# The last down projection of an MLP in four column parts instead of three, and its output tiles in another order

### What is the reference?

```python
def rmsnorm(x, w):
    xf = x.astype(jnp.float32)
    r = lax.rsqrt(jnp.mean(xf * xf, axis=-1, keepdims=True) + RMS_EPS)
    return (xf * r).astype(x.dtype) * w
...
    h = rmsnorm(x, ffn_norm_w)
    return x + jnp.square(jax.nn.relu(h @ w_up)) @ w_down      # D_MODEL 2048, D_FF 8192
...
    y_prompt = rmsnorm(xp, final_norm_w)
    y_sample = rmsnorm(xs, final_norm_w)
```

### What was edited?

The last double group's columns are split in four parts, 640 to 1040, 0 to 256, 256 to 512 and 512 to 640, in this order, and the tiles go in the order 5, 6, 7, 8, 0, 1, 2, 3, 4. Tables say after which (part, block) a tile's work stands: `TILE_AFTER` on TensorE, `TILE_LATER` on VectorE, which for eight of the nine tiles is four groups later than on TensorE. One tile stands behind the last group, where three stood before. Buffers (`yss`, `ytok`) go by the tile's place in the order.

```diff
--- before.py
+++ after.py
@@ -13,8 +13,11 @@
 PARTS_OWN = [(0, 348), (348, 348), (696, 344)]
 PARTS_Q = [(0, 352), (352, 352), (704, 336)]
 PARTS_PRE = [(0, 512), (512, 512)]
-PARTS_LAST = [(0, 384), (384, 384), (768, 272)]
-TILES_LAST = [(0, 1, 2), (3, 4, 5), (6, 7, 8)]
+PARTS_LAST = [(640, 400), (0, 256), (256, 256), (512, 128)]
+TILES_LAST = [5, 6, 7, 8, 0, 1, 2, 3, 4]
+PART_OF_TILE = {5: 0, 6: 0, 7: 0, 8: 0, 0: 1, 1: 1, 2: 2, 3: 2, 4: 3}
+TILE_AFTER = {(1, 3): 5, (1, 7): 6, (1, 11): 7, (1, 15): 8, (2, 5): 0, (2, 10): 1, (3, 0): 2, (3, 7): 3, (3, 15): 4}
+TILE_LATER = {(2, 3): 8, (1, 7): 5, (1, 11): 6, (1, 15): 7, (2, 9): 0, (2, 14): 1, (3, 4): 2, (3, 11): 3, (3, 15): 4}
 
 C_GQ, C_GK, C_GV, C_GG, C_GLR, C_AQ, C_AK, C_AV = 0, 512, 1024, 2048, 3072, 3088, 4112, 5136
 SCALE = 128 ** -0.5
@@ -1062,10 +1065,8 @@
                 for p, part in enumerate(PARTS_LAST):
                     for dc in range(16):
                         pe_down(e, gg, dc, p, part, 2)
-                        if p and dc in (5, 10, 15):
-                            pe_tile(e, TILES_LAST[p - 1][dc // 5 - 1])
-        for ti in TILES_LAST[2]:
-            pe_tile(e, ti)
+                        if (p, dc) in TILE_AFTER:
+                            pe_tile(e, TILE_AFTER[p, dc])
 
     def pe_down(e, gg, dc, p, part, hp):
         c0, n = part
@@ -1083,7 +1084,7 @@
             ps = PS.take(e, ("y", ti, q4), S["y"].at(ti, q4))
             for s in range(4):
                 kc = q4 * 4 + s
-                e.wait_ge(*S["x2"].at(7, kc, ti // 3))
+                e.wait_ge(*S["x2"].at(7, kc, PART_OF_TILE[ti]))
                 ins = e.o.transpose(ps[0:m, s * 128:(s + 1) * 128], x1T[:, kc, ti * 128:ti * 128 + m], identf[:])
             ins.then_inc(*S["full"].hit("y", ti, q4))
 
@@ -1359,13 +1360,14 @@
                     e.o.activation(out=HT[g % 2][:, fc, c0:c0 + n], in_=rl[k % 3][:, 0:n], func=AF.Square).then_inc(*S["hb"].hit(g, fc, p))
 
     def act_tile(e, ti):
-        m, ss = 128 if ti < 8 else 16, yss[ti % 2]
+        n = TILES_LAST.index(ti)
+        m, ss = 128 if ti < 8 else 16, yss[n % 2]
         for q4 in range(4):
             e.wait_ge(*S["full"].at("y", ti, q4))
-            if q4 == 0 and ti >= 2:
-                e.wait_ge(*S["y"].at(ti - 2, 3))
-            if ti or q4 >= 2:
-                e.wait_ge(*S["yr"].at("sq", *((ti, q4 - 2) if q4 >= 2 else (ti - 1, q4 + 2))))
+            if q4 == 0 and n >= 2:
+                e.wait_ge(*S["y"].at(TILES_LAST[n - 2], 3))
+            if n or q4 >= 2:
+                e.wait_ge(*S["yr"].at("sq", *((ti, q4 - 2) if q4 >= 2 else (TILES_LAST[n - 1], q4 + 2))))
             e.o.activation(out=ysq[q4 % 2][0:m, :], in_=PS.f32("y", ti, q4)[0:m, :], func=AF.Square, accum_out=ss[0:m, q4:q4 + 1]).then_inc(*S["yr"].hit("sq", ti, q4))
         e.wait_ge(*S["y"].at("v", ti))
         e.o.activation(out=ss[0:m, 5:6], in_=ss[0:m, 4:5], func=AF.Ln, scale=1.0 / 2048, bias=epsb[0:m, 0:1]).then_inc(*S["yr"].hit("ln", ti))
@@ -1384,7 +1386,7 @@
         act_attn_finish(e)
         act_wout(e)
         act_mlp(e)
-        for ti in range(9):
+        for ti in TILES_LAST:
             act_tile(e, ti)
 
 
@@ -1744,10 +1746,8 @@
                 for p, part in enumerate(PARTS_LAST):
                     for dc in range(16):
                         dve_down(e, gg, dc, p, part, 2)
-                        if p and dc in (5, 10, 15):
-                            dve_tile(e, TILES_LAST[p - 1][dc // 5 - 1])
-        for ti in TILES_LAST[2]:
-            dve_tile(e, ti)
+                        if (p, dc) in TILE_LATER:
+                            dve_tile(e, TILE_LATER[p, dc])
 
     def dve_down(e, g, dc, p, part, xp):
         c0, n = part
@@ -1757,18 +1757,19 @@
         e.o.tensor_add(out=x1T[:, dc, c0:c0 + n], in0=x1T[:, dc, c0:c0 + n], in1=PS.f32("dn", g, dc, p)[:, 0:n]).then_inc(*S["x2"].hit(g, dc, p))
 
     def dve_tile(e, ti):
-        m, ss = 128 if ti < 8 else 16, yss[ti % 2]
+        n = TILES_LAST.index(ti)
+        m, ss = 128 if ti < 8 else 16, yss[n % 2]
         e.wait_ge(*S["yr"].at("sq", ti, 3))
-        if ti >= 2:
-            e.wait_ge(*S["yr"].at("ln", ti - 2))
+        if n >= 2:
+            e.wait_ge(*S["yr"].at("ln", TILES_LAST[n - 2]))
         e.o.tensor_reduce(out=ss[0:m, 4:5], in_=ss[0:m, 0:4], axis=AX.X, op=ALU.add).then_inc(*S["y"].hit("v", ti))
         e.wait_ge(*S["yr"].at(ti))
         e.wait_ge(*S["d_fin"].at())
-        if ti >= 3:
-            e.wait_ge(*S[f"d_y{ti % 3}"].at(ti - 3))
+        if n >= 3:
+            e.wait_ge(*S[f"d_y{n % 3}"].at(TILES_LAST[n - 3]))
         for q4 in range(4):
             c = slice(q4 * 512, (q4 + 1) * 512)
-            e.o.scalar_tensor_tensor(out=ytok[ti % 3][0:m, c], in0=PS.f32("y", ti, q4)[0:m, :], scalar=ss[0:m, 6:7], in1=finB[0:m, c],
+            e.o.scalar_tensor_tensor(out=ytok[n % 3][0:m, c], in0=PS.f32("y", ti, q4)[0:m, :], scalar=ss[0:m, 6:7], in1=finB[0:m, c],
                                      op0=ALU.mult, op1=ALU.mult).then_inc(*S["y"].hit(ti, q4))
 
     def vector_program(o):
@@ -2135,12 +2136,12 @@
             e.o.dma_start(out=xres[dc % 2][:], in_=xo_d[dc * 128:(dc + 1) * 128, :]).then_inc(*S[f"d_xr{dc % 2}"].hit(dc))
         e.wait_ge(*S["full"].at("up", 15, 3, 2))
         e.o.dma_start(out=finB[:], in_=fin_d).then_inc(*S["d_fin"].hit())
-        for ti in range(9):
+        for n, ti in enumerate(TILES_LAST):
             e.wait_ge(*S["y"].at(ti, 3))
             if ti < 8:
-                e.o.dma_start(out=y_o[ti * 128:(ti + 1) * 128, :], in_=ytok[ti % 3][:]).then_inc(*S[f"d_y{ti % 3}"].hit(ti))
+                e.o.dma_start(out=y_o[ti * 128:(ti + 1) * 128, :], in_=ytok[n % 3][:]).then_inc(*S[f"d_y{n % 3}"].hit(ti))
             else:
-                e.o.dma_start(out=ys_o[:, :], in_=ytok[ti % 3][0:16, :]).then_inc(*S[f"d_y{ti % 3}"].hit(ti))
+                e.o.dma_start(out=ys_o[:, :], in_=ytok[n % 3][0:16, :]).then_inc(*S[f"d_y{n % 3}"].hit(ti))
         loads_done(e, ["d_xc0", "d_xc1", "d_xc2", "d_xc3", "d_xc4", "d_xc5", "d_xc6", "d_xc7", "d_hs", "d_hr", "d_ko0", "d_ko1", "d_ko2", "d_ko3", "d_ko4", "d_ko5", "d_vt0", "d_vt1", "d_vt2", "d_vt3", "d_vt4", "d_vt5", "d_vt6", "d_co", "d_kT", "d_q0", "d_q1", "d_qsd",
                        "d_kvst0", "d_kvst1", "d_Qb0", "d_Qb1", "d_Qb2", "d_Qb3", "d_s00", "d_s01", "d_so0", "d_so1", "d_gst",
                        "d_c0", "d_c1", "d_c2", "d_ak0", "d_ak1", "d_aq0", "d_aq1", "d_vg0", "d_vg1", "d_vg2", "d_xr0", "d_xr1", "d_fin", "d_y0", "d_y1", "d_y2"])
```

### Where does the old version spend its time?

The page is one execution under the profiler, slowest core; times in us unless marked ns, Lnnn a source line. Parts: engine busy times, 40 slices in busy tenths (PEclk is TensorE's granted clock), DMA queues, the critical chain, the costliest instruction groups (busy, mean ns, idle before and its releaser), DMA issues.

```text
span 2096.5 us, 36383 instructions; the slowest of 8 cores (2074.8 to 2096.5 us)
## 1 busy us (share of the span) xinstructions
PE 1963.3 (94%) x13820; PEld 1197.4 (57%) x13820; DVE 885.7 (42%) x1324; ACT 509.7 (24%) x952; POOL 363.6 (17%) x349
## 2 busy tenths in 40 slices
PE   5989999998799999986799999999999999999997
PEld 2444444444356454656666666666666666666666
DVE  5166365156577331345654233333323242423236
ACT  3213320236533100557711201101010102010114
POOL 0000241104414110128866200000000000000000
PEclk9999999999899999989999999999999999999999
DMA  9987556855655986428466745344351516262404
GB/s 228 228 201 234 170 142 123 142 132 136 151 113 83 167 131 155 121 42 260 131 137 161 132 77 95 68 81 82 58 104 29 108 27 121 41 121 41 81 21 164
DMA packets 102984, 253.60 MB, mean 121 GB/s; under 512 B 41904, under 2 KB 49984, under 8 KB 94864
## 3 DMA queue, kind: packets, MB, share of 16 engines
q0 software_dynamic: 29040, 136.39, 37.6%
q1 hardware_dynamic: 73488, 114.84, 17.2%
q10 hardware_dynamic: 288, 0.05, 0.0%
HBM read 349.01 MB, written 38.63 MB: 185 GB/s over the span
## 4 chain that ended last, share of the span: by engine, by line
PE 74%; DMA 8%; DVE 8%; issue 4%; ACT 4%; SPq 2%; POOL 1%; DVEq 0%; ACTq 0%; POOLq 0%
PE ps L1053 22%; PE ps L1077 21%; PE ps L626 10%; PE ps L634 8%; PE ps L1017 5%; PE ps L963 3%; DMA xs_x<-xo 2%; DMA xt_x<-xr 1%; DMA v_own<-koutx_k 1%; DVE qst_t L1526 1%; DVE lan_p L1559 1%; DMA Wt_n<-wflat 1%; DMA akT_a<-kscr 1%; DMA kscr<-kvst_t 1%; DVE prod_t L1457 1%
## 5 line engine op out<-in xcount | busy, mean ns | idle before, releaser
L1077 PE MATMUL ps<-HT_m,wd_m 128*128 128x348 bf16 (+3 forms) x3072 | 453.7, 310 | 0.3 <-ACT HT_m L1359 0.3
L1053 PE MATMUL ps<-A_n,wu_m 128*128 128x348 bf16 (+1 forms) x3072 | 452.9, 310 | 0.0
L1053 PEld LDWEIGHTS ps<-A_n,wu_m 128*128 128x128 bf16 x3072 | 300.2, 98 | 151.2
L1077 PEld LDWEIGHTS ps<-HT_m,wd_m 128*128 128x128 bf16 x3072 | 299.9, 98 | 151.6 <-issue 0.6
L626 PE MATMUL ps<-A_n,Wt_n 128*128 128x348 bf16 (+4 forms) x1536 | 280.0, 343 | 20.9 <-ACT koutx_k L1190 6.3
L1757 DVE TENSOR_TENSOR x1T_o<-x1T_o,ps 128x348 f32<-128x348 f32 (+3 forms) x384 | 196.0, 515 | 238.5 <-PE ps L1077 238.5
L1359 ACT ACTIVATE HT_m<-rl_o 128x348 bf16<-128x348 f32 (+1 forms) x192 | 94.2, 492 | 744.1 <-DVE rl_o L1737 744.1
L1737 DVE SCALAR_TENSOR_TENSOR rl_o<-ps,rBo_n 128x348 f32<-128x348 f32 (+1 forms) x192 | 99.3, 519 | 349.7 <-PE ps L1053 344.1
L626 PEld LDWEIGHTS ps<-A_n,Wt_n 128*128 128x128 bf16 x1536 | 153.1, 102 | 132.8 <-issue 34.0
L634 PE MATMUL ps<-Wt_n,A_n 128*128 128x512 bf16 x912 | 206.5, 385 | 5.5 <-DMA Wt_n<-wflat 2.6
L634 PEld LDWEIGHTS ps<-Wt_n,A_n 128*128 128x128 bf16 x912 | 88.6, 99 | 111.1 <-issue 12.5
(11 more groups left out here) (319 smaller groups left out, 1939.3 us busy)
## 6 DMA issues: line engine op xcount, KB each, us to landing
wu_m<-wu_flat POOLq DMA_DIRECT2D x16, 2048.0 KB, 13.3
wd_m<-w_down POOLq DMA_DIRECT2D x16, 2048.0 KB, 23.7
Wt_n<-wflat POOLq DMA_DIRECT2D x26, 1024.0 KB, 16.0
xc_n<-xT SPq DMA_DIRECT2D x28, 512.0 KB, 5.3
xs_x<-xT SPq DMA_DIRECT2D x17, 512.0 KB, 9.1
xt_x<-xr POOLq DMA_DIRECT2D x11, 768.0 KB, 10.2
xres_o<-xo SPq DMA_DIRECT2D x16, 520.0 KB, 5.2
wo_o<-wo_flat POOLq DMA_DIRECT2D x8, 1024.0 KB, 11.3
```

The costliest lines, as they stand in the source:

```text
L1053: ins = e.o.matmul(ps[:, 0:n], lhsT=ub[:, kc, fc * 128:(fc + 1) * 128], rhs=A[:, kc, c0:c0 + n], start=kc == 0, stop=kc == 15)
L1077: ins = e.o.matmul(ps[:, 0:n], lhsT=wd[g % 2][:, fc, dc * 128:(dc + 1) * 128], rhs=HT[g % 2][:, fc, c0:c0 + n], start=f8 == 0, stop=f8 == 7)
```

### What were the times without the change?

| | |
|---|---|
| time, median of 3 (lowest to highest) | 2115.3 us (2112.98 to 2115.58) |
| the profiled execution's own time | 2098.0 us |
| span of its slowest core, core 1 | 2096.5 us |
| PE / DVE / ACT busy share of the span | 94% / 42% / 24% |
| last double group's down matmuls begin | 2009.9 us |
| last down matmul ends (chain of waits) | 2075.9 us |
| PE busy, 2048 to 2055 / 2055 to 2080 / 2080 to 2097 us | 7.00 of 7 / 24.36 of 25 / 4.90 of 17 us |
| granted TensorE clock, 1980 to 2080 us | 1.00 |
| store of a 128-token tile, issue to landing (median) | 3.8 us |

### Faster or slower?

Run time went up by 1.3%.

| | before | after |
|---|---|---|
| median time | 2115.4 us | 2141.9 us |
| ratio, 95% interval | | 1.0126, 1.0083 to 1.0170 |
| last stage (first down matmul of the last double group to the end), cores 0 to 7 | 86.5 to 86.6 us | 111.5 to 113.0 us |
| of it, up to the last down matmul, slowest core | 65.9 us | 102.0 us |
| of it, the tail behind it, slowest core | 20.6 us | 11.0 us |

The kernel became 26.5 us slower, and the stage that the change touches grew by 25.0 to 26.4 us, depending on the core. The ratio leaves out executions in which a die was disturbed.

A forecast was written before the change was run, and what follows sets the result against it. The last stage was taken as PE's time up to the last projection matmul, then the tail. Terms -9.8 + 3.5 + 5.7 + 21 made +20.4 us, taken as +19 for slack: 2134 us, range 2125 to 2141.

The forecast's parts named there:

- narrow matmuls: Four column parts in the last stage: 128 columns can't beat the 98 ns weight load, so +5.7 us.
- a deduction of 1.4 us for slack: Slack between projection groups should absorb part of the waiting, so +19 us was taken instead of the summed +20.4.
- The tail: After the last projection matmul: two of three tiles removed, so 20.6 us becomes 10.8, -9.8 us.
- Tiles of transposes ahead of the last matmul: On PE before the tail: two more tiles of transposes at 1.75 us each, +3.5 us.
- Waits at the banks: PE waits for a tile's first PSUM bank: five times 2.3 us, three times 3.2 with slower transposes, 21 us.

### Why was the prediction wrong?

The prediction was slower, +19 us, 2134 us with a range up to 2141; measured were 2141.9, +26.5. Direction and main cause were right. The steps that failed: TensorE's lower clock behind the waits, about 7 us, was not in the sum at all; the tiles moved ahead of the last matmul were counted as two and are three; the narrow matmuls were priced 5 us too high; and a deduction of 1.4 us for slack did not hold.

**Main cause, shown.** VectorE's work on a finished tile stands four projection groups later than TensorE's transposes. The ring of eight PSUM banks allows exactly those four groups beside the tile's four banks, so PE reaches the tile's first bank just before VectorE starts on the tile. In the trace of the changed kernel PE waits eight times, 2.2 to 2.6 us each, 18.7 us, and the granted clock in that stretch is 0.89 instead of 1.00. With VectorE's work put back to TensorE's place alone, all else as changed, the last stage took 88.0 us instead of 113.0 and the kernel was at 0.9998 of the time before (0.9969 to 1.0028). With the setback alone, put into the kernel before, the time rose by 0.8% (0.61 to 1.0).

**The tail, forecast at -9.8 us:** 20.6 became 11.0, -9.6. The size was right, the count of tiles was not: the tail before had four tiles, one of them the 16-token tile at the end, and three went. Scalings in it began 3.64 us apart (2079.94 and 2083.58), so three tiles are 10.9 us; from the start of the last scaling to the end it is 5.6 us before (2090.86 to 2096.5) and 6.9 after (2132.50 to 2139.4), where the last tile is a full one.

**Tiles of transposes ahead of the last matmul, forecast as two at 1.75 us, +3.5:** the price was right, 16 transposes take 1.75 us at full clock, but three tiles moved there, +5.2. This term was 1.7 us too small.

**Waits at the banks, forecast at about 2.3 us each:** measured 2.2 to 2.6 us each. Right in place, number and size: 21 us were forecast, of them 18.4 in idle time, where 18.7 were measured, and 2.6 for transposes at the scaling's pace. The further step, that slack between groups would absorb 1.4 us of it, failed: nothing was absorbed, since PE got to the bank first all eight times.

**Narrow matmuls, forecast at +5.7 us because 128 columns could not go faster than the 98 ns of a weight load:** this step failed. In the changed kernel the chain of waits has

```profile
2121.84 1.80 PE ps L1078 x32
```

that is 56 ns a matmul, and the weight loads of the same stretch follow each other at 59 ns:

```profile
2121.57 1.88 PEld L1078 LDWEIGHTS ps<-HT_m,wd_m 128*128 128x128 bf16 x32
```

The 98 ns in the table of groups are the mean duration of one load, and loads overlap; a duration is not a rate. With 170 ns a matmul at 400 columns (with the setback taken out, the 128 of them and four groups of 256 columns took 25.26 us, and such four groups 3.51), 110 at 256 (3.51 us for 32) and 56 at 128, the four parts take 128 x (170 + 110 + 110 + 56) ns = 57.1 us against 56.4 before: +0.7, not +5.7. The Trainium skill, "TensorE: Matmul & The Clock Gate", "Back-to-back issue gap", gives N / 2.4 + 2.5 ns for the isolated gap, 56 ns at 128 columns, and about 81 ns as the sustained figure; this trace agrees with the first.

**TensorE's clock, not in the forecast at all:** this is the largest error, and without it the time would have stayed inside the range. On core 5, the slowest, the granted clock fell after five of the eight waits, while in the kernel before PE had no gap in that stretch. With the setback cut from four groups to two, the waits were 0.5 to 1.4 us and the clock stayed at 1.00; the instructions are the same, and PE was busy with them for 50.2 us from the first tile's transposes to the last down matmul, where in the changed kernel it was busy for 57.2. That is 7 us for the clock, about a quarter of the whole loss. With the setback taken out PE was busy for 48.5 us; the 1.7 us between that and 50.2 are not the clock, which was 1.00 in both. The same page of the Trainium skill, "A second HAM failure mode: psum-queue depth-cycling", says of another kernel, with matmuls of 512 columns, that short idle moments of PE between groups that cycle through PSUM banks made the clock swing between its two levels; the trace agrees, 0.54 to 1.00 in the windows of this stage.

The stage grew by 26.4 us on the slowest cores. The sum by what was measured, in us: tail -9.6, transposes of three tiles +5.2, columns +0.7, PE idle +19.1 (19.4 for 0.3 by the windows, of it 18.7 in the eight waits), clock +7.1, and what is left of PE's busy time, +3.9. That last term was not separated by a run of its own; the rows show transposes and 128-column groups spaced by the scaling of the bank that they wait for (2.6 us for 16 transposes instead of 1.75, 0.66 us a group instead of 0.45), of which the forecast had 2.6. Part of this is luck: the 5 us too much for the weight load hid two thirds of the 7 us missing for the clock, so the total looks better than the reasoning was.

**Where the gain of the shorter tail went.** Even without the setback the new order gains nothing: 9.6 us less in the tail, 11.1 more ahead of it (77.0 for 65.9). Of those, 5.2 are the three tiles' transposes, 0.7 the columns and 2.5 the two waits in the 128-column part. The remaining 2.7 fit the pace at which banks come free, which no run separates.

### What carries over to other kernels?

Where several kinds of work share one ring of buffers, count the takers between a buffer's taking and its next use: the engine that frees it must start on it at least its own latency before the last of them, and delaying that work "until the producer is busy" up to the full depth of the ring turns all of the latency into a wait. Long waits on TensorE also have to be priced with the clock behind them: here 18.7 us of waits of 2.2 to 2.6 us each cost another 7 us, while waits of 0.5 to 1.4 us cost nothing in clock. And moving work from a tail into the stream gives back only the difference: a tile in the tail cost 3.6 us (two scalings began at 2079.94 and 2083.58), and a tile in the stream 1.75 us of PE plus whatever its banks hold up. Count from the code which tiles stand behind the last group: here one placed "after block 15" of the last part was already there.

### What did the hardware show unexpectedly?

Eight waits of nearly the same length, 2.2 to 2.6 us, were followed by a lower clock only in part, and not by the same ones on every core. Behind the first, core 5's granted clock was 0.56 and the 16 transposes took 3.45 us; on core 0 it was 1.00 and they took the 2.60 us of the scaling's pace:

```profile
2042.65 2.60 PE L1088 MATMUL ps<-identf_c,x1T_o 128*128 128x128 f32 x16 [2.36 <-DVE ytok_f L1772]
```

The last stage therefore took 111.5 us on core 0 and 113.0 on core 5 with the same instructions, and with the setback alone 101.1 to 106.3 us, while without long waits (setback of two groups or none) all eight cores agree within 0.2 us. What decides it for one wait stays open.
